# Time mixing: the inverse's transposes made by the vector engine in 32x32 blocks, the unit matrix added on POOL

## What was changed

At each level only one product is made, into Xn; DVE writes X, the form with every 32x32 block transposed, from Xn. Up to level 4 the inverse is block diagonal with blocks of at most 32, so this is its transpose. The first transpose is made by DVE too. The unit matrix is added by POOL, and ScalarE copies bT out of PSUM where DVE did.

```diff
@@ POOL @@
+            def eye(t, g):
+
+                pool.wait_ge(s["zb_in"], 2 * t + g + 1)
+                diag = AM[:, t % SLOTS, group[g], ZB, :]
+                nc.gpsimd.tensor_tensor(diag, diag, each(c_eye, HP), ALU.add).then_inc(s["eye_in"], 1)
+
...
                 if has(t - 2):
                     finish(t - 2)
+                if has(t + 1):
+                    eye(t + 1, 0)
+                    eye(t + 1, 1)
                 if has(t + 2):
                     norm_k(t + 2)
@@ DVE @@
             def blocks_of_two(t, g):
 
                 a = AM[:, t % SLOTS, group[g], ZB, :]
-                dve.wait_ge(s["zb_in"], 2 * t + g + 1)
-                v.tensor_tensor(a, a, each(c_eye, HP), ALU.add).then_inc(s["eye_in"], 1)
                 dve.wait_ge(s["eye_in"], 2 * t + g + 1)
-                if t:
-                    dve.wait_ge(s["tx_mm"], tx_count(t - 1, L, g))
-                v.tensor_tensor(TX[:, g, 1, :, :], a, each(c_first, HP), ALU.mult).then_inc(s["x1"], 1)
+                first = X[:, t % SLOTS, group[g], :]
+                v.tensor_tensor(first, a, each(c_first, HP), ALU.mult).then_inc(s["x1"], 1)
+                dve.wait_ge(s["x1"], 2 * t + g + 1)
+                v.transpose(flat(Xn[:, group[g], :]), flat(first)).then_inc(s["x_first"], 1)
 
             def level(t, lv):
                 for g in range(2):
+                    if lv > 1:
+                        dve.wait_ge(s["tx_new"], level_count(t, lv - 1, g))
+                        v.transpose(flat(X[:, t % SLOTS, group[g], :]), flat(Xn[:, group[g], :]))
                     dve.wait_ge(s["y_mm"], level_count(t, lv, g))
...
-                     (level, t, 5), (norm_c, t - 2), (turned, t + 1, 0), (turned, t + 1, 1), (prep_bonus, t + 1),
-                     (mask_zb, t + 1, 0), (blocks_of_two, t + 1, 0), (mask_zb, t + 1, 1), (blocks_of_two, t + 1, 1),
+                     (level, t, 5), (norm_c, t - 2), (turned, t + 1), (prep_bonus, t + 1),
+                     (mask_zb, t + 1, 0), (mask_zb, t + 1, 1), (blocks_of_two, t + 1, 0), (blocks_of_two, t + 1, 1),
                      (prep_ss, t + 2)])
@@ ACT @@
             def turned(t, j):
 
+                if j == "b":
+                    act.wait_ge(s["b_T"], t + 1)
+                    a.copy(bT[:], bank[turn_bank["b"]]).then_inc(s["b_out"], 1)
+                    return
...
             def new_tx(t, lv):
 
                 for g in range(2):
-                    act.wait_ge(s["tx_mm"], tx_count(t, lv, g))
-                    if lv == 0:
-                        m = a.copy(flat(TX[:, g, 0, :, :]), bank[g][:, 0:GW])
-                    elif lv < L - 1:
-                        m = a.copy(TX[:, g].rearrange("p x u n -> p (x u n)"), bank[g])
-                    elif lv == L - 1:
-
-                        a.copy(flat(TX[:, g, 0]), bank[g][:, 0:GW])
-                        m = a.copy(flat(X[:, t % SLOTS, group[g], :]), bank[g][:, GW:])
+                    act.wait_ge(s["tx_mm"], level_count(t, lv, g))
+                    if lv < L:
+                        m = a.copy(flat(Xn[:, group[g], :]), bank[g][:, 0:GW])
                     else:
@@ PE @@
-            def blocks_of_two(t, g):
-                pe.wait_ge(s["x1"], 2 * t + g + 1)
-                if t:
-                    pe.wait_ge(s["tx_new"], tx_count(t - 1, L, g))
-                for q, e, r_, col in each_head():
-                    m = mm(bank[g][r_, col], TX[r_, g, 1, q, :], c_eye[r_, :], start=True, stop=True)
-                m.then_inc(s["tx_mm"], 1)
-
             def level_y(t, lv):
                 for g in range(2):
-                    pe.wait_ge(s["tx_new"], tx_count(t, lv - 1, g))
+                    if lv > 1:
+                        pe.wait_ge(s["tx_new"], level_count(t, lv - 1, g))
+                    else:
+                        pe.wait_ge(s["x_first"], 2 * t + g + 1)
+                        if t:
+                            pe.wait_ge(s["tx_new"], level_count(t - 1, L, g))
...
                     for q, e, r_, col in each_head():
-                        m = mm(bank[g][r_, col], AM[r_, t % SLOTS, HP * g + q, ZB, :], TX[r_, g, 0, q, :], start=True, stop=True)
+                        m = mm(bank[g][r_, col], AM[r_, t % SLOTS, HP * g + q, ZB, :], Xn[r_, HP * g + q, :], start=True, stop=True)
...
             def level_tx(t, lv):
...
                     for q, e, r_, col in each_head():
-                        mm(bank[g][r_, col], TX[r_, g, 1, q, :], Ym[r_, HP * g + q, :], start=True, stop=True)
-                    for q, e, r_, _ in each_head():
-                        m = mm(bank[g][r_, GW + HD * q:GW + HD * (q + 1)], Ym[r_, HP * g + q, :], TX[r_, g, 1, q, :], start=True, stop=True)
+                        m = mm(bank[g][r_, col], X[r_, t % SLOTS, HP * g + q, :], Ym[r_, HP * g + q, :], start=True, stop=True)
                     m.then_inc(s["tx_mm"], 1)
```

More of the change, by code:

```diff
@@ L609, in time_mix @@
         X = sb("X", [P, SLOTS, UNITS, CHUNK])
-        TX = sb("TX", [P, NCH, 2, HP, CHUNK])
+        Xn = sb("Xn", [P, UNITS, CHUNK])
         Ym = sb("Ym", [P, UNITS, CHUNK])
@@ L622, in time_mix @@
                  "cum cprev exps pprev pend_mm pend z_nat b_nat k_nat r_nat rk bonus z_T b_T k_T r_T z_out b_out k_out r_out a_mm "
-                 "zb_in masked eye_in x1 y_mm ym tx_mm tx_new zk_mm rhs_mm rhs u_mm u s_mm s_new out_mm y_out "
+                 "zb_in masked eye_in x1 x_first y_mm ym tx_mm tx_new zk_mm rhs_mm rhs u_mm u s_mm s_new out_mm y_out "
                  "centred ysq var rstd ynorm gated stored0 stored1 pool dve", kept)
@@ L657, in level_count @@
             return 2 * (L * t + lv - 1) + g + 1
-        def tx_count(t, lv, g):
-            return 2 * (LEVELS * t + lv) + g + 1
         a_product = psum[:, S_BANK:S_BANK + 2, GW:]
@@ L803, in _ @@
             raw_rows()
+            eye(0, 0)
+            eye(0, 1)
             for t in range(STEPS):
@@ L908, in state, with turned @@
                 v.tensor_tensor(Sn, Sn, over(pend[:, t % PEND_RING, HP * c:HP * (c + 1)], HD), ALU.mult).then_inc(s["s_new"], 1)
[L910 to L914, removed]
+            def turned(t):
+                dve.wait_ge(s["k_T"], t + 1)
+                v.tensor_copy(kT[:], bank[turn_bank["k"]]).then_inc(s["k_out"], 1)
             def mask_zb(t, g):
@@ L963, in _ @@
             prep_ss(1)
-            turned(0, 0)
-            turned(0, 1)
+            turned(0)
             for g in range(2):
                 mask_zb(0, g)
+            for g in range(2):
                 blocks_of_two(0, g)
@@ L1010, in turned @@
             def turned(t, j):
-                sem, done = (("z_T", "z_out"), ("r_T", "r_out"))[j]
+                if j == "b":
+                    act.wait_ge(s["b_T"], t + 1)
+                    a.copy(bT[:], bank[turn_bank["b"]]).then_inc(s["b_out"], 1)
+                    return
+                sem, done = {"z": ("z_T", "z_out"), "r": ("r_T", "r_out")}[j]
                 act.wait_ge(s[sem], t + 1)
-                a.copy(zr[:, t % SLOTS, :, :, j, :], bank[turn_bank["zr"[j]]].rearrange("p (l e i) -> p l e i", l=PAIRS, e=2))\
+                a.copy(zr[:, t % SLOTS, :, :, "zr".index(j), :], bank[turn_bank[j]].rearrange("p (l e i) -> p l e i", l=PAIRS, e=2))\
                     .then_inc(s[done], 1)
@@ L1068, in _ @@
             prep_tanh(1)
-            turned(0, 0)
-            turned(0, 1)
+            for name in "bzr":
+                turned(0, name)
             for t in range(STEPS):
-                run([(new_tx, t, 0), (rec_rhs, t - 1, 0), (new_tx, t, 1), (prep_exps, t + 1), (rec_u, t - 1, 0), (prep_pprev, t + 1),
+                run([(rec_rhs, t - 1, 0), (new_tx, t, 1), (prep_exps, t + 1), (rec_u, t - 1, 0), (prep_pprev, t + 1),
                      (new_tx, t, 2), (prep_pend, t + 1), (norm_sq, t - 2), (rec_y, t - 1, 0), (prep_lora, t + 2), (new_tx, t, 3),
                      (rec_rhs, t - 1, 1), (rec_u, t - 1, 1), (new_tx, t, 4), (prep_tanh, t + 2), (prep_sq, t + 2),
-                     (new_tx, t, 5), (turned, t + 1, 0), (turned, t + 1, 1), (rec_y, t - 1, 1)])
+                     (turned, t + 1, "b"), (new_tx, t, 5), (turned, t + 1, "z"), (turned, t + 1, "r"), (rec_y, t - 1, 1)])
         @block.tensor
@@ L1170, in level_y @@
                                 m = mm(bank[g][high_rows[e], HB * q:HB * (q + 1)], AM[low_rows[e], t % SLOTS, HP * g + q, ZB, HB:],
-                                       TX[low_rows[e], g, 0, q, 0:HB], start=True, stop=True)
+                                       Xn[low_rows[e], HP * g + q, 0:HB], start=True, stop=True)
                         m.then_inc(s["y_mm"], 1)
@@ L1228, in rec @@
                     if c == 0:
-                        pe.wait_ge(s["tx_new"], tx_count(t, L, 1))
+                        pe.wait_ge(s["tx_new"], level_count(t, L, 1))
                         if has(t + 1):
@@ L1264, in _ @@
             for t in range(STEPS):
```

(2 more changed lines are left out.)

## What the kernel has to compute

```python
def wkv7_scan(r, decay, k, v, kk, a, s0):
    def step(S, inp):
        r_t, w_t, k_t, v_t, kk_t, a_t = inp
        sa = jnp.einsum('bhij,bhj->bhi', S, -kk_t)
        S = (S * w_t[:, :, None, :] + sa[..., None] * (kk_t * a_t)[:, :, None, :]
             + v_t[..., None] * k_t[:, :, None, :])
        return S, jnp.einsum('bhij,bhj->bhi', S, r_t)
```

## Where the time went without the edit

| what | value |
|---|---|
| time, median of 3 (range) | 2028.68 us (2027.58 to 2029.81) |
| the profiled execution's own time | 2025.14 us |
| its span on the slowest core | 2023.4 us |
| spans of the 8 cores | 2004.0 to 2023.4 us |
| busy over the whole span: PE, DVE, ACT, POOL | 1739.0, 848.3, 424.1, 710.2 us |
| granted TensorE clock, mean of each core | 0.939 to 0.944 |
| time mixing: its stretch on the profiled core | about 763 to 1284 us |

### Profiler output for the unedited kernel

The page is one execution under the profiler, slowest core; times in us unless marked ns, Lnnn a source line. Parts: engine busy times, 40 slices in busy tenths (PEclk is TensorE's granted clock), DMA queues, the critical chain, the costliest instruction groups (busy, mean ns, idle before and its releaser), DMA issues. The chain is left out here.

```text
span 2023.4 us, 49402 instructions; the slowest of 8 cores (2004.0 to 2023.4 us)
## 1 busy us (share of the span) xinstructions
PE 1739.0 (86%) x21905; PEld 1539.9 (76%) x21905; DVE 848.3 (42%) x1662; ACT 424.1 (21%) x1010; POOL 710.2 (35%) x396
## 2 busy tenths in 40 slices
PE   6799999999999968999988999389979999968345
PEld 6699999999999957888877888368857777746221
DVE  3200122222234136777776777486570000045133
ACT  2200000000021123454444444221120000035010
POOL 3022210221124123455544544478534566300111
PEclk9899999999999979999999999789979999989577
DMA  6522334444331343234364320147223333255412
GB/s 163 145 69 86 93 114 145 141 136 130 118 95 48 90 100 71 43 59 81 62 159 113 74 48 14 40 163 251 66 85 116 126 122 125 95 146 168 157 49 80
DMA packets 126981, 211.86 MB, mean 105 GB/s; under 512 B 16485, under 2 KB 78024, under 8 KB 126402
## 3 DMA queue, kind: packets, MB, share of 16 engines
q1 hardware_dynamic: 110018, 147.37, 24.3%
q0 software_dynamic: 16064, 50.41, 10.2%
q10 hardware_dynamic: 688, 10.93, 2.0%
HBM read 145.41 MB, written 75.81 MB: 109 GB/s over the span
## 5 line engine op out<-in xcount | busy, mean ns | idle before, releaser
L212 PE MATMUL ei_ps<-ei_w_high,x_high 128*128 128x340 f32 (+6 forms) x1144 | 359.4, 314 | 35.3 <-DVE x_low L263 20.7
L212 PE MATMUL ei_ps<-ei_w_low,x_high 128*128 128x340 f32 (+6 forms) x1144 | 358.7, 314 | 0.0
L212 PE MATMUL ei_ps<-ei_w_high,x_low 128*128 128x340 f32 (+6 forms) x1144 | 358.7, 314 | 0.0
L212 PEld LDWEIGHTS ei_ps<-ei_w_high,x_high 128*128 128x128 f32 (+1 forms) x1144 | 212.6, 186 | 37.5 <-DVE x_low L263 32.9
L190 POOL TENSOR_TENSOR ei_w_high<-ei_w,ei_one 128x2720 fp32r<-128x2720 f32 (+4 forms) x12 | 53.9, 4493 | 493.2 <-PE ei_ps L212 483.7
L212 PEld LDWEIGHTS ei_ps<-ei_w_low,x_high 128*128 128x128 f32 (+1 forms) x1144 | 212.8, 186 | 1.1
L212 PEld LDWEIGHTS ei_ps<-ei_w_high,x_low 128*128 128x128 f32 (+1 forms) x1144 | 212.6, 186 | 1.1
L423 PE MATMUL oi_ps<-oi_w_high,x_high 128*128 128x512 f32 (+1 forms) x352 | 144.0, 409 | 12.7 <-POOL oi_w_low L394 6.2
L423 PE MATMUL oi_ps<-oi_w_low,x_high 128*128 128x512 f32 (+1 forms) x352 | 141.7, 402 | 0.0
L423 PE MATMUL oi_ps<-oi_w_high,x_low 128*128 128x512 f32 (+1 forms) x352 | 141.6, 402 | 0.0
L286 DVE TENSOR_TENSOR ei_stage<-ei_ps,ei_mu 128x336 f32<-128x336 f32 (+5 forms) x85 | 42.8, 504 | 223.0 <-PE ei_ps L212 223.0
(11 more groups left out here) (299 smaller groups left out, 3701.3 us busy)
## 6 DMA issues: line engine op xcount, KB each, us to landing
oi_w<-in_odd_w_in POOLq DMA_DIRECT2D x8, 2048.0 KB, 9.0
em_rkv<-s_p SPq DMA_DIRECT2D x32, 384.0 KB, 5.5
em_rkv<-s_p_before POOLq DMA_DIRECT2D x32, 384.0 KB, 6.5
s_p<-oi_stage SPq DMA_DIRECT2D x42, 256.0 KB
s_p<-ei_stage SPq DMA_DIRECT2D x60, 168.0 KB
s_p_before<-ei_stage SPq DMA_DIRECT2D x60, 168.0 KB
ei_x_in<-in_xT SPq DMA_DIRECT2D x15, 512.0 KB, 7.3
out_kv_sample<-in_cache ACTq DMA_DIRECT2D x15, 512.0 KB, 4.5
```

The source lines that it names most:

```text
L212: mm = nc.tensor.matmul(ps[n % NB][0:rows, 0:cw], x[:, k, :], w[:, k, :], start=(k == 0 and i == 0), stop=(k == KD - 1 and i == 2))
```

## A guess before measuring

The vector engine was to become longest in the time mixing: 422 to 436 us of work plus about 50 idle gives 470 to 490 us, a gain of about 40, so 1987 us, range 1966 to 2014.

## Timing with the edit

The edit hardly moved the run time (-0.48%).

The changed kernel takes 2019.38 us (median of 6 runs) against 2028.99 us for the kernel before beside it. The ratio is 0.9952, with a 95% interval from 0.9938 to 0.9966: 0.5% faster, about 10 us, where 42 were forecast. The time lies outside the forecast range. The profiled execution took 2018.06 us; its slowest core spans 2016.3 us. (Executions in which one die ran slower as a whole are left out of every ratio, but not of the medians, which they raise by up to 7 us.)

A forecast was written before the change was run, and what follows sets the result against it.

The forecast's parts named there:

- What TensorE loses: Time mixing: each inverse level's second product (90.5 us) and the first transpose (22.5) go, 113 us at most.
- What a transpose costs: Vector engine, time mixing: ten added transposes for each of 17 tiles, 425 to 500 ns each, 71 to 85 us.
- the named way to end slower: If a transpose takes about 1 us: vector work some 520 us, stage 540, kernel near 2048; chance of slower 0.07.
- How much idle time is left: Vector engine, time mixing: of 141 us idle it keeps about 50, so the stage takes 470 to 490 us.
- The additions on POOL: Tile start: unit-matrix additions on POOL nearly hide; two cost perhaps 0.7 us each against 0.42 before.
- The round trip that goes: Tile start: the missing TensorE round trip pays for POOL's additions, perhaps 0.7 us each against 0.42.

The follow-up runs named there:

- level 1 first: Changed kernel with Ym of level 1 put ahead of the masks and key-norm sums in the vector engine's list, same work: 2014.23 us, ratio 0.9948.

## Review

### Why the prediction was wrong

The prediction reasoned with sums per engine. TensorE is relieved, the vector engine becomes the longest with 422 to 436 us, and the time mixing ends a bit above that sum, 40 us sooner than before. The direction was right, the size was not: the stage became 7.8 us shorter (547.0 to 539.2 us, means of the cores) and the kernel 9.6 us. What failed is the step from the vector engine's work to the length of the stage: two engines that wait for each other don't end when the longer one's sum is done.

**The main cause.** The transposes stand in the chain of the levels, between ScalarE's copy of one result and the masking of the next, with TensorE waiting behind them. With the eight level transposes of each tile left out the stage took 518.8 us (mean of the cores), against 547.0 before and 539.2 with the whole change. So the change without them is worth 28.2 us, and they give back 20.4 of these. The ratios of the whole kernel to the kernel before agree: 0.9952 with the change, 0.9872 without the level transposes, 0.9887 with them moved. With as many transposes of the same size made in the vector engine's own waits, the stage took 521.7 us, although that engine was then busy for 90% of the time. So 17.5 of the 20.4 us are owed to the place; the other 2.9 lie within the spread of the cores.

This is not the whole shortfall of some 32 us against the 40 that were forecast. Without the level transposes some 12 us are still missing. In that run TensorE still waits 36.4 us for Ym and 13.4 us for the first Xn on core 0 (3.7 us for Ym and 13.8 us for the first transposed form before the change), and it spends 73 us at half clock (34 before). How these 12 us divide between the new start of the tile and the clock is not shown.

Step by step:

- *What TensorE loses.* "113 us at most" of products go, and 353 to 385 of 465.6 us of work were to stay, so 81 to 113 us less. The products did go, but over the stage TensorE's busy time fell only from 483.5 to 438.4 us on core 0. A good part of what is missing is the clock: the two 128x512 products of each tile take 985 ns each where they took 673. With the time at half clock counted half, the fall would be 75 us (an estimate from the traces, mean of the cores). So TensorE stayed the busiest engine, and the vector engine (417.4 us) did not become it. That the second product matters is shown: put back unread, it makes the stage 53 us longer (592.0 us) and the kernel 2.2% slower than the kernel before.
- *What a transpose costs.* Estimated at 425 to 500 ns, measured at 430 to 445 ns, 73.6 us in all. This step held, and the named way to end slower (1 us each) did not come. The sum built on it did not: the vector engine's busy time was to grow by 43 to 57 us and grew by 19 (398.6 to 417.4 us on core 0), in part because the multiplication that writes bn took 671 ns instead of 1268. The Trainium skill, "VectorE: DVE Perf Modes", section "Rules for kernel authors", calls this engine's transpose the fastest for 32x32 blocks. That can be so of one operation, while the tile is still no shorter for it here.
- *How much idle time is left.* This is the step that failed. The vector engine was to be the longest engine, with 422 to 436 us of work, and to keep "about 50" of its 141 idle us, and the stage was to last as long as the two together. On core 0 it was idle for 146 us before and is busy for 417.4 us of 538 now, so it keeps 121. (The 521 us that the forecast started from leave out the start of the stage: from the first to the last product that core took 550.3 us.) It does not shed its idle time, because its list runs in order and it still waits for products of TensorE (30.6 us for the first masked products alone), while TensorE waits 62.4 us for it, about 18 before. Per tile at full clock TensorE has 4.0 us less to do and idles 3.0 us more (5.5 us against 2.5); some 0.9 of these 3.0 go when the level transposes are left out.
- *The clock.* The prediction took TensorE's full clock as given. In the changed kernel 104 us of the stage run at half clock, 34 before, in stretches of 3.4 or 6.8 us behind gaps of TensorE. Of 96 steady tiles (12 on each of 8 cores), the 15 without such a stretch take 29.6 us (median), 57 with up to 3.4 us of it take 30.7, and 24 with more take 31.1. Before, 95 of the 96 tiles ran at full clock and took 30.3. So at full clock a tile gained some 0.7 us against this median, and the clock takes that back. The 15 tiles are not a fair sample: eight of them are the first steady tile of each core, which took 29.9 us before and so gained only 0.3; the other seven take 29.5. With unread products in the two gaps at the tile's start half clock fell to 57 us, and the stage became 5.3 us shorter with more work in it, in one execution each; the ratio of the whole kernel (0.9953 against 0.9952) doesn't confirm it. The clock overlaps with the main cause: without the level transposes half clock fell to 73 us. Tiles with equally many stretches at half clock tell the two apart: 29.6 us with the change and 28.4 without the level transposes for none, 30.7 and 29.5 for one. That is 1.2 us a tile at the same clock, some 14 of the 20.7 us by which the 12 tiles got shorter; the other 6 or so came with fewer stretches (an estimate from these means).
- *The additions on POOL.* They "should nearly hide". They don't: the vector engine waits 11.4 us for them in the stage, and the multiplication behind takes 602 ns instead of 425. The Trainium skill, "GPSIMD Engine Reference", section "Specifications", says that POOL and the vector engine contend for their shared interface to SBUF when an operation of the latter has two SBUF inputs. The trace agrees: with the addition on the vector engine again this multiplication took 425 ns. For the stage it made no difference (538.9 against 539.2 us), while the half clock grew from 104 to 112 us.
- *The round trip that goes.* The missing first transpose on TensorE was to pay for POOL. From the first masked product to the first Ym it took 4.5 us before and 5.9 us after (mean over 12 tiles of all cores), and still 5.5 with the addition back on the vector engine. It did not pay.

### What to carry to other kernels

When work moves from one engine to another, ask first whether it stays on the same chain. In a loop whose steps go around several engines, the sum of an engine's work can say little even at 80% or 90% busy; here the place in the chain said most. A test that settles it is cheap: make as much work of the same kind at a place where the engine waits anyway, and see whether the time stays down. And where TensorE is relieved until it waits, look at its granted clock before counting the gain.

### What the runs showed of the hardware

- The half clock can come back with every tile. On core 0 of the changed kernel six tiles in a row take 30.7 to 30.8 us, each with one stretch of 3.4 us at half clock about 1.4 us behind the same operation of the tile. Tiles without such a stretch take 29.6 us, and the ones before varied between 29.9 and 31.8 us on core 2. Tiles with one stretch of 3.4 us are 1.0 to 1.2 us longer than tiles with none in the changed kernel (29.6 to 30.7), with the unit matrix back on the vector engine (29.1 to 30.1) and with the level transposes left out (28.4 to 29.5) or moved (28.6 to 29.7). With TensorE's gaps filled, level 1 first or the second product put back it is only 0.4 to 0.7 us.
- More work on TensorE does not by itself keep the clock up. 40 unread products in the two gaps halved the half clock (104 to 57 us), while the second product of levels 1 to 4, about twice as much work (97.9 against 46.7 us busy) but not in those gaps, left it at 114 us.
- The tile with the loads of the next stage in it stalls less: 40.8 us before, 36.0 after, 42.1 with the second product back. In the kernel before TensorE waits there for 4.1 us, 3.3 of them at one time, for nothing that the profile shows ("issue"), while the DMA share is twice that of other tiles (0.66 against 0.35). The program is shorter now (its instruction queue moved 2.49 MB, 2.85 before), so a late supply of instructions may be the reason. That is only argued, not shown, and the other runs with as few products took 37.0 to 38.5 us for this tile, so part of the 4.8 us may be chance.
